# The high half of a weighted one-hot: eight scaled activations on ScalarE in place of one half of a VectorE multiply

## The edit

The high half of `pick1` moves from DVE to ACT. DVE's line 981 becomes a multiply of 8 x 64 elements that makes the low half alone. ACT makes the high half in eight activations per span, one for each token, of 64 columns: a copy of `match1` with the token's weights as its scale, one value per partition, read from `sel_t` at an address that depends on the loop. ACT waits for `matched` before the eight, and tells PE by a new semaphore `hi_picks`, for which PE waits too. ACT's list is now: the eight of span 0; then for every span s the eight of span s+1 and then the spread of span s. So the eight of a span stand ahead of the spread of the span before. `weight_split` is made as before.

```
+                def weigh_hi(i, c):
+                    act.wait_ge(matched, i * 2 + (TOK // SPAN * h + c + 1))
+                    for m in range(SPAN):
+                        ins = act.activation(pick1[:, c % 2, 0, m, :], match1[:, c % 2, m, :], ACT.Copy,
+                                             scale=sel_t[:, 2, bass.ds(i * (2 * SPAN) + (SPAN * c + m), 1)])
+                    ins.then_inc(hi_picks, 1)
+                def spread_out(i, c):
+                    act.wait_ge(picks_free, i * 2 + (TOK // SPAN * h + c + 3))
+                    act.activation(coefs[:, k0:, bass.ds(i * (2 * SPAN) + SPAN * c, SPAN)],
+                                   ps[:, c, :].rearrange("p (m k) -> p k m", m=SPAN)[:, k0:, :], ACT.Copy).then_inc(spread, 1)
+                weigh_hi(0, 0)
+                with act.Fori(0, TOK // (2 * SPAN) - 1) as i:
                     for c in range(2):
-                        act.wait_ge(picks_free, i * 2 + (TOK // SPAN * h + c + 3))
-                        act.activation(coefs[...], ps[...], ACT.Copy).then_inc(spread, 1)
+                        weigh_hi(i, c + 1)
+                        spread_out(i, c)
+                weigh_hi(TOK // (2 * SPAN) - 1, 1)
+                for c in range(2):
+                    spread_out(TOK // (2 * SPAN) - 1, c)
...
-                        dve.tensor_tensor(pick1[:, c, :, :, :], match1[:, c, :, :].unsqueeze(1).to_broadcast([P, 2, SPAN, HB]),
-                                          weight_split[:, :, span].bitcast(F32).unsqueeze(3).to_broadcast([P, 2, SPAN, HB]),
+                        dve.tensor_tensor(pick1[:, c, 1, :, :], match1[:, c, :, :],
+                                          weight_split[:, 1, span].bitcast(F32).unsqueeze(2).to_broadcast([P, SPAN, HB]),
                                           ALU.mult).then_inc(picks_ready, 1)
...
                         pe.wait_ge(picks_ready, i * 2 + (TOK // SPAN * h + c + 1))
+                        pe.wait_ge(hi_picks, i * 2 + (TOK // SPAN * h + c + 1))
                         pe.wait_ge(spread, i * 2 + (TOK // SPAN * h + c + 1))
```

More of the change, by code:

```diff
@@ L189, in encoder @@
     picks_free, weighed = S("picks_free"), S("weighed")
-    matched, picks_ready, spread = S("matched"), S("picks_ready"), S("spread")
+    matched, picks_ready, hi_picks, spread = S("matched"), S("picks_ready"), S("hi_picks"), S("spread")
     u_turned, a_free, c_made, c_hi_ready, c_lo_ready, total_done, y_half = (
@@ L569, in _ @@
                 k0 = 0 if h else EARLY
-                with act.Fori(0, TOK // (2 * SPAN)) as i:
-                    for c in range(2):
-                        act.wait_ge(picks_free, i * 2 + (TOK // SPAN * h + c + 3))
-                        act.activation(coefs[:, k0:, bass.ds(i * (2 * SPAN) + SPAN * c, SPAN)],
-                                       ps[:, c, :].rearrange("p (m k) -> p k m", m=SPAN)[:, k0:, :], ACT.Copy).then_inc(spread, 1)
+                def weigh_hi(i, c):
[10 more added lines that the diff above has]
+                with act.Fori(0, TOK // (2 * SPAN) - 1) as i:
+                    for c in range(2):
+                        weigh_hi(i, c + 1)
[3 more added lines that the diff above has]
+                    spread_out(TOK // (2 * SPAN) - 1, c)
                 leave(act, "act"); n += 1
```

## The program it belongs to

```
v1, i1 = top_k(s[:, :, 0], 16)            # 128 keys on each side
v2, i2 = top_k(s[:, :, 1], 16)
e = i1[ci // 16] * 128 + i2[ci % 16]      # 128 experts of each token
g = softmax(cv)                           # their weights
a = einsum('ckd,cd->ck', u_emb[e], h)
coef = gelu(a) * g
out = einsum('ck,ckd->cd', coef, v_emb[e])
```

## Where the time went without the edit

| what | us |
|---|---|
| median of 3 runs | 4197.26 |
| lowest and highest run | 4193.86, 4200.23 |
| span of the profiled execution | 4193.2 |
| first coefficient stretch, 2416.8 to 2595.4 | 178.6 |
| second coefficient stretch, 3212.4 to 3325.7 | 113.3 |

### One profiled run, no edit

One profiled execution on the slowest core, in us unless ns is written; L12 is line 12 of the kernel. 1 busy time (PEld: TensorE's weight loads), 2 busy tenths in 40 slices (PEclk: granted clock), 3 DMA queues, 4 the chain that ended last, 5 costly groups with the idle time before them and its releaser, 6 DMA issues.

```text
span 4193.2 us, 60957 instructions
## 1 busy us (share of the span) xinstructions
PE 3546.2 (85%) x22046; PEld 3217.2 (77%) x22046; DVE 3103.5 (74%) x3905; ACT 1421.7 (34%) x1936; POOL 835.7 (20%) x772
## 2 busy tenths in 40 slices
PE   7997988852996338978888867999998999999998
PEld 6876987752775228976888857997887999998886
DVE  4654444468898777877789999887787777777786
ACT  4544433321443113333432201334442233333443
POOL 0000000000223543222111266222221012121221
PEclk9999998986998668989999956999998699999999
DMA  5651655532998888989877856998886188888887
GB/s 188 193 162 51 181 152 174 176 110 107 355 333 318 302 317 329 362 321 329 314 266 289 297 179 210 337 360 311 330 329 245 55 320 313 302 313 307 327 332 293
DMA packets 288251, 1099.78 MB, mean 262 GB/s; under 512 B 24832, under 2 KB 25216, under 8 KB 219008
## 3 DMA queue, kind: packets, MB, share of 16 engines
q1 hardware_dynamic: 208640, 528.55, 37.1%
q0 software_dynamic: 73728, 536.90, 33.8%
q10 hardware_dynamic: 5760, 32.80, 2.1%
HBM read 1087.67 MB, written 10.49 MB: 262 GB/s over the span
## 4 chain that ended last, share of the span: by engine, by line
PE 63%; DVE 14%; issue 11%; DMA 4%; POOL 4%; ACT 2%; DVEq 0%; ACTq 0%; PEldq 0%; POOLq 0%; PEld 0%; SPq 0%
PE ps L1083 17%; PE ps L1135 13%; PE ps L1307 13%; PE ps L1079 9%; PE ps L1280 5%; PE ps L1118 4%; POOL rows L305 3%; DVE rows L638 3%; DMA w<-v_emb 2%; DVE w_lo L655 2%; DVE pick L981 1%; DMA w<-w_out 1%; DVE w_lo L622 1%; ACT w_hi L327 1%; DMA gvec<-g_ffn_b 1%
## 5 line engine op out<-in xcount | busy, mean ns | idle before, releaser
L622 DVE TENSOR_TENSOR w_lo<-w,w_hi 128x1024 fp32r<-128x1024 f32 x752 | 918.9, 1224 | 642.4 <-ACT w_hi L327 589.9
L327 ACT ACTIVATE w_hi<-w 128x1024 fp32r<-128x1024 f32 x752 | 795.9, 1060 | 1244.6 <-PE ps L1083 375.3
L303 POOL TENSOR_TENSOR tick<-iota 128x1 f32<-128x1 f32 x256 | 167.8, 655 | 3201.0 <-DVE acc L642 1246.0
L638 DVE CUSTOM_DVE_ANT_0 rows<-rows,h 128x2048 f32<-128x2048 f32 x256 | 583.6, 2284 | 33.2 <-DMA rows<-u_emb,stage_i 31.2
L642 DVE SCALAR_TENSOR_TENSOR acc<-rows,stage_d,acc 128x2048 f32<-128x2048 f32 x256 | 600.3, 2345 | 6.5 <-DVE stage_d L633 5.4
L655 DVE TENSOR_TENSOR w_lo<-ps,w_hi 128x1024 fp32r<-128x1024 f32 x256 | 312.2, 1220 | 170.4 <-ACT w_hi L394 167.6
L394 ACT ACTIVATE w_hi<-ps 128x1024 fp32r<-128x1024 f32 x256 | 262.9, 1028 | 434.5 <-PE ps L1118 421.7
L305 POOL DMA_INDIRECT rows<-v_emb,stage_i x256 | 348.9, 1363 | 57.4 <-issue 39.3
L305 POOL DMA_INDIRECT rows<-u_emb,stage_i x256 | 318.8, 1246 | 57.7 <-issue 41.0
L1135 PE MATMUL ps<-ht_hi,w_lo 128*128 128x256 f32 x2048 | 292.3, 286 | 37.8 <-DVE w_lo L655 37.5
L1079 PE MATMUL ps<-w_lo,ht_hi 128*128 128x512 f32 x1024 | 281.3, 397 | 40.7 <-DVE w_lo L622 40.7
(11 more groups left out here) (180 smaller groups left out, 5157.5 us busy)
## 6 DMA issues: line engine op xcount, KB each, us to landing
w<-w_in SPq DMA_DIRECT2D x320, 512.0 KB
w<-u_emb SPq DMA_DIRECT2D x256, 512.0 KB
w<-v_emb SPq DMA_DIRECT2D x256, 512.0 KB
w<-w_out SPq DMA_DIRECT2D x64, 512.0 KB
w<-w_pq SPq DMA_DIRECT2D x64, 512.0 KB
w<-w_br_b SPq DMA_DIRECT2D x32, 512.0 KB
xin<-x ACTq DMA_DIRECT2D x4, 2048.0 KB, 8.9
w<-w_br_a SPq DMA_DIRECT2D x16, 512.0 KB
```

The source lines that it names most:

```text
L327: act.activation(w_hi[:, j % 2, :, :], w[:, j % RING, :, :], ACT.Copy).then_inc(hi_ready, 1)
L622: dve.tensor_tensor(w_lo[:, j % 2, :, :], w[:, j % RING, :, :], w_hi[:, j % 2, :, :].bitcast(F32), ALU.subtract).then_inc(lo_ready, 1)
L638: dve.tensor_tensor_reduce(out=row, in0=row, in1=h2[0][:, t, :], scale=1.0, scalar=0.0, op0=ALU.mult, op1=ALU.add, accum_out=stage_d[:, j: ...
```

## Timing with the edit

The edit hardly moved the run time (+0.35%).

The changed kernel takes 4209.84 us (median of 5 runs, 4202.45 to 4215.06), the kernel before 4195.36 in the same comparison: ratio **1.0035**, 95% interval 1.0023 to 1.0048: slower by a third of a per cent, clear of no change. The profiled execution took 4209.84 us, with a span of 4208.0, 14.8 us over the span before.

What follows compares the result with a forecast made beforehand. DVE was taken to bound the first stretch, PE the second. Periods +11.4, head -0.17 and tail -0.50 made +10.7 us, the second stretch nothing: 4197.3 + 10.7 = 4208.0 us, range 4196 to 4221.

Steps and rivals of the forecast that it cites:

- The first stretch: The first of two coefficient stretches, where DVE was busy 176.3 of 178.6 us; forecast to grow by 10.7 us.
- distance p: Start-to-start distance of ACT's eight activations, taken as 0.24 us; the change was to break even at 0.1925.
- the 30 periods: First stretch, first early weighing to that of span 30: 0.38 us more each of 5.52, +11.4 us in all.
- the head: Start of the first stretch: match of span 1 0.54 us earlier, its weighing 3.25 instead of 2.88 after it, -0.17 us.
- the tail: End of the first stretch: early weighing of span 30 to that of span 31 takes 3.80 instead of 4.30, -0.50 us.
- two bounds of p: Limits for the activations' distance: low end 0.145 us from the squares, high end 0.33 with no overlap at all.
- I take nothing: Second stretch: the eight end 2.99 us after the match, PE needs them at 3.42, so no cost was forecast.
- own sign of being wrong: Second stretch: PE waiting for `hi_picks` there was one of the signs that would show the prediction wrong.
- The free column: Rival: scale column fetched during the activation before, p 0.145, -12.5 us in the first stretch, 4184.8 us total; chance 0.10.
- The half-hidden column: Rival: p near 0.20, as an exponential from PSUM has it, +0.9 us, 4198.2 us total; chance 0.16.
- eight without overlap: Rival: p near 0.33, +33 us in the first stretch and +6.5 in the second, 4237 us; chance 0.10.
- The starved sequencer: Other half of the 4237 us rival: ACT's sequencer can't feed the eight, each needing a register step; shared chance 0.10.

Runs made afterwards that it cites:

- e2: Changed kernel with the eight activations as plain copies without the scale column: first stretch 163.37 us, total 4181.60 us, ratio 0.9977 to the kernel before.
- e1: Changed kernel with ACT's wait for y_half moved to the spreads of the second stretch: second stretch 114.24 us, total 4203.16 us, ratio 1.0029 to the kernel before.
- e3: Changed kernel with DVE's turn put ahead of the early weighing in the first stretch: that stretch 162.45 us, total 4183.25 us, ratio 0.9986 to the kernel before.
- e4: Kernel before with DVE's multiply making the low half alone, which PE reads twice: first stretch 161.63 us, total 4173.08 us, ratio 0.9953 to the kernel before.
- e7_before_turn_first: Kernel before with DVE's turn put ahead of the early weighing in the first stretch: that stretch 179.26 us, total 4193.64 us, ratio 1.0004 to the kernel before.

## Afterwards

### Why the prediction was right, and where it was not

*The first stretch* was right in its working and its size. The distance p was taken as 0.24 and measured 0.238; the early weighing was forecast 3.25 us after the match and came there; the loss was forecast as 10.7 us and is 10.4 from 178.65 to 189.05. The pieces agree too: the 30 periods cost 11.2 (forecast 11.4), the head gives back 0.25 (0.17) and the tail 0.56 (0.50). One agreement inside is luck: the first of the eight was put at 0.81 after the match's start and stands at 0.82, but with a handover of 0.13 and nothing for the register step, where the runs show 0.04 and 0.10. The two bounds of p were real too: 0.146 without the column (e2) stands at the low end of 0.145, and each activation lasts 332 ns, the high end if they hadn't overlapped. The Trainium skill, "ScalarE: Activation LUTs", section "What ACT_TABLE_LOAD costs", gives 186 ns, 0.833 ns per column, 93 ns for a column operand and 93 ns of overlap; for 64 columns that makes an estimated 332 ns of length and 239 from start to start, without the column 239 and 146. The runs agree to a nanosecond or two (332 and 238; 239 and 146 without the column), here for a scale column.

*The step that failed* is "I take nothing" for the second stretch. Its steady part was right: the eight cost PE no gap, and a span stays at 3.41 us. (The price given there beyond p = 0.30, 31 x 0.08, should be 31 x 0.07 by its own sum of seven distances; nothing hung on it.) Its head was not looked at. The prediction's own sign of being wrong came there: PE waits for `hi_picks` in this stretch, once. I read the list of ACT from its first spread on, and left out what stood ahead of it: the wait for `y_half`. Before, it cost nothing, since the first spread isn't needed for two spans of PE; the 18.3 us that ACT stood in it were off the path. The eight moved PE's first operand behind it. In e1, which moves the wait alone, 5.9 of the 6.9 us come back. The forecast of the total, 4208.0 against 4209.84 us, owes part of its nearness to offsets: the stretches lost 17.3 us, the rest of the profiled execution gained 2.5, and the kernel before stood at 4195.36 in this comparison, 1.9 under the 4197.26 that I started from. That the 2.5 has to do with the change is not shown; the time between the stretches varies by more from kernel to kernel.

*The rivals.* The free column is refuted by line 575's lengths, and e2 shows that it would have given about what its price said: 163.4 us in the stretch, 15.3 under before. The rival's sum had 12.5; it put the first of the eight at 0.81, where e2, with no register step either, has 0.72, and over 30 periods that is most of the difference. The half-hidden column needed p near 0.20 and eight without overlap p near 0.33; p is 0.238. The starved sequencer is refuted too: the steps last 46 ns, and within the eight no activation is late.

*What the prediction didn't see* is how little was needed to keep the saving. It priced the wait on DVE, and named what is queued behind it, but took the order there as given. With the turn ahead of the weighing (e3), nearly the whole saving is there: 16.2 us in the stretch, where e4 shows 17.0.

### What to carry to other kernels

When work moves to an idle engine, its place in that engine's list matters more than its length: find what now stands behind it, who waits for that, and whether that waiter's next step is what the moved work itself waits for, since then the sum of the loop is the new period if it is longer than what set the period before. Read the list of the receiving engine from the entry of the stage on: a wait that was harmless ahead of a late consumer becomes exposed when an early producer is put behind it. And before giving up such a change, look for work on the waiting engine that can stand ahead of the wait; here one swapped pair of steps turned +10.4 us into -16.2.

### What the runs showed of the hardware that was not expected

GpSimd's small `tick` (line 303, one column) differs by more than ten times between kernels that give it the same work. By groups of GpSimd from 2417 to 2570, in the kernel before, in e7_before_turn_first, in e4_low_only, in the changed kernel and in e3_turn_first:

```profile
L303 POOL TENSOR_TENSOR tick<-iota 128x1 f32<-128x1 f32 x13 | 37.4, 2877 | 54.6 <-DVE acc L642 54.6
```

```profile
L303 POOL TENSOR_TENSOR tick<-iota 128x1 f32<-128x1 f32 x14 | 2.7, 193 | 85.0 <-DVE acc L642 85.0
```

```profile
L303 POOL TENSOR_TENSOR tick<-iota 128x1 f32<-128x1 f32 x16 | 35.3, 2208 | 57.7 <-DVE acc L642 57.7
```

```profile
L303 POOL TENSOR_TENSOR tick<-iota 128x1 f32<-128x1 f32 x13 | 7.8, 604 | 120.3 <-DVE acc L658 120.3
```

```profile
L303 POOL TENSOR_TENSOR tick<-iota 128x1 f32<-128x1 f32 x15 | 2.9, 193 | 82.4 <-DVE acc L658 82.4
```

It starts when a turn ends. The kernel before and e7 have the same instructions and keep VectorE equally busy (176.3 us in both first stretches); in e7 the early weighing and not the match comes behind the turn, and a `tick` takes 0.19 us, as in e3, instead of 2.88. So it depends on what VectorE does beside it and not on how busy VectorE is. That order isn't all, though: the changed kernel has the order of e4, and a `tick` takes 0.60 us there, ending some 0.05 us after the match ends, where in e4 and in the kernel before nearly all end some 0.05 us after `pick1`. What decides between the two was not tried. VectorE waits for no `tick` and no gather in the first stretch of any kernel here, so no time hung on it.
